# Pinning ScalarE's activation-table sets by hand in a two-stack transformer kernel on one Trainium2 core

### What does this kernel compute?

```python
def rms_norm(x, g):
    return x * lax.rsqrt(jnp.mean(x * x, -1, keepdims=True) + EPS) * g
# first stack, per block (2 of them)
h = rms_norm(x, g_norm1) * (1 + sc1) + sh1
q_lat, kv_lat, k_rope, q_sb, k_sb, v_sb, gate_mla, gate_sb = split(h @ w_in + b_in)
q, k = rms_norm(heads of rms_norm(q_lat) @ w_uq), rms_norm(heads of rms_norm(kv_lat) @ w_ukv, k_rope)
y_mla = causal_softmax_attention(rope(q), rope(k), v)          # exp
y_sb = stick_breaking_attention(q_sb, k_sb, v_sb)              # log_sigmoid, cumsum, exp
x = x + gt1 * (sigmoid(gate_mla) * (y_mla @ w_mla) + sigmoid(gate_sb) * (y_sb @ w_sb)) @ w_out
h = rms_norm(x, g_norm2) * (1 + sc2) + sh2
a, v = split(causal_conv(h @ w_up)); x = x + gt2 * ((silu(a) * v) @ w_down)
# second stack, per layer (2 of them): two attentions of 8 heads with RMS-normed q and k,
# a short convolution, three sigmoid gates, then 16 experts that choose their tokens
x = x + gt1 * (sum of sigmoid(gate_i) * (branch_i @ w_i)) @ w_out
aff = softmax(h2 @ w_router); gate, idx = top_k(aff, 32 of 256 tokens for each expert)
y_e = (silu(h2[idx] @ w_g) * (h2[idx] @ w_u)) @ w_d;  x = x + gt2 * scatter_add(y_e * gate)
```

### Which lines change?

The program names the sets itself. `natural_log_exp_and_others` holds the logarithm and the exponential; `sigmoid_and_others` holds the sigmoid. ACT loads the first (`logs_and_exps`) ahead of the loops, ahead of each wait that stands before a norm, and at the ends of phases; it loads the second (`sigmoids`) behind the root of the second norm, behind the router's exponential, and ahead of the second gate of the first stack. The first stack's first gate (`gates` 0) comes while exponentials are still to follow. It is now moved out of its bank with its bias added (Identity), and its sigmoid is taken in place, once the second set is loaded, by one added activation of 128x512 numbers; DVE waits for that one (`first_gate`) at its first merge. Loads that the program doesn't name are still put in by the tool chain.

```diff
@@ names and counts: first_gate is added to PER["b1"] and to the list of semaphores
+            def logs_and_exps():
+                nc.scalar.preload_act_table_set("natural_log_exp_and_others")
+
+            def sigmoids():
+                nc.scalar.preload_act_table_set("sigmoid_and_others")
...
-                    bank = R.bank("gates", t)
-                    A(sig1[:, t % 2, 0:T], bank[:, 0:T], ACT.Sigmoid, bias=q1("b_gm", t))
-                    A(sig1[:, t % 2, T:512], bank[:, T:512], ACT.Sigmoid, bias=q1("b_gs", t)).then_inc(*R.freed("gates", t))
+                    bank, func = R.bank("gates", t), ACT.Sigmoid if t else ACT.Identity
+                    A(sig1[:, t % 2, 0:T], bank[:, 0:T], func, bias=q1("b_gm", t))
+                    A(sig1[:, t % 2, T:512], bank[:, T:512], func, bias=q1("b_gs", t)).then_inc(*R.freed("gates", t))
 
                 for job, i in mla_heads():
                     if job == "gates":
+                        if i == 1:
+                            sigmoids()
+                            act.wait_ge(*R.evac("gates", 0))
+                            A(sig1[:, 0], sig1[:, 0], ACT.Sigmoid).then_inc(*first_gate.inc())
                         both_gates(i)
...
                 for t in range(2, KT):
                     both_gates(t)
+                logs_and_exps()
                 act.wait_ge(*R.evac("out", KT - 1))
                 squares(T)
                 act.wait_ge(*R.evac("ss2"))
                 root(ms[:, 0], rs[:, 0], ms[:, 2])
+                sigmoids()
                 shifts(24, T)
...
+                logs_and_exps()
                 act.wait_ge(*hid_ready.take(3))
                 act.wait_ge(*R.evac("down", KT - 1))
...
                 act.wait_ge(*logits_ready.take())
                 A(lg[:, 0:nt // P], lg[:, 0:nt // P], ACT.Exp).then_inc(*probs_ready.inc())
+                sigmoids()
                 for i in range(2 * nt // P):
...
                 for t in range(KT):
                     if b == "c" or t >= 2:
                         gate(b, t, nt)
+                logs_and_exps()
                 act.wait_ge(*R.evac("br" + b, KT - 1))
...
             act.wait_ge(par_in, 32)
+            logs_and_exps()
             with act.Fori(0, 2) as L:
...
                 R.phase(f"e{layer}", GROUPS - 1)
+                logs_and_exps()
                 act.wait_ge(*R.evac("scat", KT - 1))
...
                     dve.wait_ge(*R.full("br", t))
-                    dve.wait_ge(*R.evac("gates", t))
+                    dve.wait_ge(*(R.evac("gates", t) if t else first_gate.take()))
```

More of the change, by code:

```diff
@@ L210 @@
         "softplus_ready": 1, "lat_ready": 1, "q_scaled": 1, "k_scaled": 1, "q_ready": 1, "k_ready": 1,
-        "top_ready": 8, "probs_normed": 8, "merged_ready": 8, "hid_ready": 22,
+        "top_ready": 8, "probs_normed": 8, "merged_ready": 8, "hid_ready": 22, "first_gate": 1,
     },
@@ L498, in two_stacks @@
                  "angle_ready", "rows_ready", "picked_ready", "egate_ready", "logits_ready", "affinities_ready",
-                 "slots_ready", "qb_moved")
+                 "slots_ready", "qb_moved", "first_gate")
         (sq_ready, root_ready, h_scaled, h_ready, act_step, dve_step, log_ready, softplus_ready,
@@ L502, in two_stacks @@
          merged_ready, conv_ready, gate_ready, hid_ready, c_ready, product_done, angle_ready, rows_ready, picked_ready,
-         egate_ready, logits_ready, affinities_ready, slots_ready, qb_moved) = [book.semaphore(n) for n in names]
+         egate_ready, logits_ready, affinities_ready, slots_ready, qb_moved, first_gate) = [book.semaphore(n) for n in names]
         c_in, const_in, par_in, x_in, second_in, pos_in, out_done = [ctx.enter_context(nc.semaphore(n)) for n in (
```

### Where does the old version spend its time?

How to read it: one execution, slowest core, us unless ns; L and a number is a source line. 1 busy time by engine, 2 the same in 40 slices (tenths; PEclk the granted TensorE clock), 3 DMA queues, 4 the chain that set the end, 5 groups by cost and what they waited for, 6 DMA issues and landing times.

```text
span 3115.3 us, 29192 instructions
## 1 busy us (share of the span) xinstructions
PE 2769.7 (89%) x11360; PEld 1699.1 (55%) x11360; DVE 1057.2 (34%) x2374; ACT 653.8 (21%) x1252; POOL 2.9 (0%) x8
## 2 busy tenths in 40 slices
PE   5899998999999889899997888988878997888787
PEld 4687887778888434344444432432546686333232
DVE  6512651531660255655251210110255623011011
ACT  2421211321210453240001111111362301000000
POOL 0000000000000000000000000000000000000000
PEclk8999999999999989889998899999989898999999
DMA  8514564605555110403323699999521463999998
GB/s 355 244 54 162 225 247 150 270 30 224 192 216 197 54 54 1 171 19 155 115 105 139 258 427 429 429 428 429 214 81 63 181 243 135 378 428 429 429 428 346
DMA packets 51499, 711.32 MB, mean 228 GB/s; under 512 B 5507, under 2 KB 7827, under 8 KB 8389
## 3 DMA queue, kind: packets, MB, share of 16 engines
q1 hardware_dynamic: 50886, 708.00, 55.3%
q0 software_dynamic: 512, 1.93, 0.2%
HBM read 708.85 MB, written 1.05 MB: 228 GB/s over the span
## 4 chain that ended last, share of the span: by engine, by line
PE 66%; DMA 21%; DVE 7%; ACT 4%; issue 3%; SPq 0%; DVEq 0%; PEldq 0%; ACTq 0%
PE bank L561 65%; DMA ring<-weights 20%; PE bank L560 2%; DVE ring L1295 1%; ACT L1032 1%; DVE work L1320 1%; DVE work L1321 1%; ACT work L1032 0%; ACT work L1033 0%; DVE X L1339 0%; DVE work L1315 0%; DVE small L1497 0%; DVE work L1514 0%; ACT h L1026 0%; DVE work L1377 0%
## 5 line engine op out<-in xcount | busy, mean ns | idle before, releaser
L561 PE MATMUL bank<-h,ring 128*128 128x256 f32 (+1 forms) x3840 | 1032.3, 429 | 54.1 <-ACT h L1039 45.7
L561 PEld LDWEIGHTS bank<-h,ring 128*128 128x128 f32 x3840 | 742.4, 194 | 327.5 <-issue 197.0
L561 PE MATMUL bank<-ring,work 128*64 128x512 f32 x3072 | 690.1, 596 | 132.6 <-DMA ring<-weights 129.9
L561 PEld LDWEIGHTS bank<-ring,work 128*64 128x64 f32 x3072 | 214.2, 137 | 581.9 <-issue 415.9
L561 PE MATMUL bank<-work,ring 128*128 128x256 f32 (+1 forms) x1728 | 452.1, 419 | 3.2 <-issue 3.2
L561 PEld LDWEIGHTS bank<-work,ring 128*128 128x128 f32 x1728 | 327.8, 190 | 116.9 <-issue 80.8
L561 PE MATMUL bank<-work 128*128 (+5 forms) x1312 | 287.2, 420 | 21.4 <-issue 5.9
L1632 DVE TENSOR_TENSOR work<-bank,work 128x512 f32<-128x512 f32 x32 | 22.1, 691 | 648.4 <-ACT work L1217 648.4
L561 PEld LDWEIGHTS bank<-work 128*128 128x128 f32 (+2 forms) x1312 | 177.9, 197 | 117.1 <-issue 76.8
L1295 DVE SCALAR_TENSOR_TENSOR ring<-ring,crow 128x1024 f32<-128x1024 f32 x192 | 228.1, 1220 | 0.3
L1339 DVE SCALAR_TENSOR_TENSOR X<-bank,mod,X 128x256 f32<-128x256 f32 x152 | 68.1, 482 | 250.1 <-PE bank L561 249.5
(11 more groups left out here) (162 smaller groups left out, 1430.7 us busy)
## 6 DMA issues: line engine op xcount, KB each, us to landing
ring<-weights SPq DMA_DIRECT2D x336, 2048.0 KB, 20.0
X<-x_cols SPq DMA_DIRECT2D x1, 1024.0 KB, 18.2
X<-x_cols POOLq DMA_DIRECT2D x1, 1024.0 KB, 19.1
out<-X SPq DMA_DIRECT2D x1, 1024.0 KB, 4.8
cst<-const SPq DMA_DIRECT2D x1, 914.0 KB, 5.0
cst<-const POOLq DMA_DIRECT2D x1, 640.0 KB, 24.5
pars<-par SPq DMA_DIRECT2D x1, 275.0 KB
work<-positions POOLq DMA_DIRECT2D x1, 128.0 KB, 7.6
```

The source lines that it names most:

```text
L561: nc.tensor.matmul(o, l, r, start=start, stop=stop)
```

### What were the times without the change?

| | |
|---|---|
| median of 3 runs | 3118.06 us (3115.67 to 3124.12) |
| the profiled execution | 3117.14 us, of which 3115.3 us is the span from the first to the last instruction |
| PE busy | 2769.7 us, 89% of the span |
| DVE busy | 1057.2 us, 34% |
| ACT busy | 653.8 us, 21% |
| weights moved | 711.32 MB, 228 GB/s on average |
| TensorE's granted clock | 0.954 of full speed on average |

### What did the forecast say?

PE holds 66% of the chain and weight transfers 21%, so ACT's loads count only where PE waits. Sum 1.28 + 2.26 + 6.6 + 2.56 + 6.64 + 14.94 = 34.28, from 3117.14 to 3082.8 us; range 3069 to 3094.

### What happened to the run time?

The edit saved 1.5% of the run time.

The changed kernel takes 3071.86 us in the median of 4 runs (3068.07 to 3072.34), the kernel before 3117.85 beside it (4 runs, 3115.67 to 3124.12): a ratio of 0.9847 with a 95% interval of 0.983 to 0.9864. That is 46.0 us, where 34.3 were forecast; the time lies in the range, near its lower end. It lies outside the bounds of the prediction's own sum, 3074 to 3091, and inside the 3066 to 3074 of its first rival, the clock.

The account below looks back on a forecast made before the run.

Parts of the forecast that it names:

- the prediction's own sum: Whole kernel: the phases' terms sum to 34.28 us gained, 3082.8 us, bounds 3074 to 3091, chance 0.70.
- first rival: Behind norm waits PE runs at half clock; shorter waits spare three to six such stretches: 3066 to 3074, chance 0.12.
- What a load on the way is worth: Each load PE waits for costs 1.28 us, without the skill page's further 1380 ns of drain.
- First norms of the first stack: First block loses one load, 1.28; second block gains 0.98 at DVE's loop start plus 1.28 for the exponential's load, 2.26.
- Head norms: First stack's softplus and q and k heads: PE's waits of 0.98 and 2.30 go, 3.3 a block, 6.6 both.
- Second norms: First stack: exponential's load goes, 1.28 a block, 2.56; added sigmoid load fits ACT's idle 1.47 with 0.19 to spare.
- `d0`: Second stack: first norm 1.28, last two head tiles 3.5, second attention 0.58, second norm 1.28; sum 6.64.
- `d1`: Second stack: head tiles 11.8 (5.0, 1.7, 5.1), first norm 1.28, second attention 0.58, second norm 1.28; sum 14.94.
- the one on the last two tiles: End of `d1`'s head tiles, PE idle: two waits like the 4.62 shown lose 2.56 each, 5.1.
- the four tiles before: `d1` head tiles: four waits of 1.26 go and PE's own work, 4.58 a tile, becomes the bound: 5.0.
- Experts and added loads at nothing: Eight expert loads hidden by weight transfers, 0; loads around convolution, behind router's exponential and ahead of shifts hidden, first gate 0.
- the lower ends of the terms: All terms at their lower end, with the added loads uncovered: about 24 us gained, 3093.

Follow-up runs that it names:

- the one with the waits filled: The run called two loads, plus 2 and 5 useless products in PE's two waits ahead of the first scores of each block: 3076.85 us.
- one load: Changed kernel with one load put back between logarithm and exponential of the k heads' root, in both first-stack blocks: 3079.76 us.
- two loads: As one load, with a second load between the exponential and the square in each block, four in all: 3084.89 us.

### Why was the prediction right, and which steps were off?

*What a load on the way is worth: 1.28, no drain.* Right, by the earlier trace rows and by the run with loads in the tiles.

*First norms of the first stack, 1.28 and 2.26.* Right in the main: PE's wait falls by 1.4 in the first block (15.82 to 14.39) and by 1.27 and 0.65 in the second (3.21 to 1.94, 5.12 to 4.47), 1.9 for 2.26; DVE's loop start caps the second, as the step said.

*Head norms, 3.3 a block.* Right in the sum of the waits, 3.2 in each block, and in part by luck. The softplus's wait of 0.98 goes as reckoned, but the wait of 2.30, which was to come near zero, keeps 1.12. What fills the sum is a wait of 1.09 for ACT ahead of the product before the scores, which the step did not name. Before and after, first block:

```profile
148.22 2.88 PE L561 MATMUL bank<-work,X 128*128 128x256 f32 x16 [1.09 <-ACT work L1074]
144.93 2.78 PE L561 MATMUL bank<-work,X 128*128 128x256 f32 x16
```

What the step left out is behind them: the scores, at half clock for a stretch before and at full clock after, 3.2 more in each block. This is the largest miss, 6.5 of the 11.7 that separate 34.3 from 46.0, and the two runs with loads and the one with the waits filled show it.

*Second norms, 1.28 a block.* Right in waits (1.28 each); the work behind is another 1.0 shorter in each block. The added load fits with 0.17 to spare, where 0.19 was reckoned.

*`d0`, 6.64.* The first norm 1.28, the tail 3.0 for 3.5, the second attention 0.7 for 0.58; at the second norm the wait for the logits falls from 12.74 to 11.46. Waits of the router's work behind it account for another 1.7, of which 0.7 is given back by work at a different clock. Near enough.

*`d1`, 14.94.* Waits 11.8; that the phase's total, 15.3, is so near is luck, since 3.5 of it is work. The mis-sized step is the one on the last two tiles, "lose 2.56 each: 5.1". They lost 1.30 and 1.28. The logarithm's load begins as soon as ACT is done with the root of the tile before, and ends before DVE has formed the mean; the kernel before had ACT idle 1.95 ahead of that logarithm, as this timeline of the last tile in the kernel before shows; the prediction did not read it there. The run with that load alone confirms it.

```profile
2310.47 1.28 ACT L1031 ACT_TABLE_LOAD   x1
...
2313.70 0.42 ACT L1031 ACTIVATE work<-work 128x256 f32<-128x256 f32 x1 [1.95 <-DVE work L1315]
2314.13 1.28 ACT L1032 ACT_TABLE_LOAD   x1
```
The same slip does not matter in the four tiles before, where PE's own work caps the gain; 5.0 was right, and the cycle fell to 4.3 instead of 4.58, as PE's small products now run on without a break.

*Experts and added loads at nothing.* Right: `e0` 0.0, the first gate 0, the pair around the convolution 0. One sum is off without consequence: the lower ends of the terms come to 25.0, and with the second stack's added loads uncovered, 5.1, to 19.9, not to about 24; the time came out at the other end.

So the waits were forecast at 34.3 and measured at 32.6. The first rival, the clock, was not a rival but came on top: about 10.3 of the 12.2 of shorter work, for the 9 to 17 that it was priced at. Given a chance of 0.12, it is what brought the time below the sum's own bounds; the range held because it had been drawn to take in half of it. The reason against it in the prediction, that the long waits remain waits, holds in the main for the norms (1.0 behind each second norm) and missed the shorter waits of 2.30: at 1.12, without the loads, the scores behind them ran at full clock in this trace.

The remaining 1.2 of 46.0 lies between spans and medians of single runs and is not explained.

### What carries over to other kernels?

Ask of every table load not whether ACT is busy but whether the input of the next function has arrived when the load ends: the load between two functions of one dependent chain counts whole, the one ahead of the chain was mostly hidden here by the sum that the chain waits for, and counted only by what it outlasts that. Price a wait of PE together with the work behind it: here two loads of 1.28 cost 7.9, most of it in work at half clock behind them. Where PE must wait for a norm, products that nobody needs, sized to end just before the wait does, gave nearly half as much again as the change under study; products that end late take it back.

### What was not expected of the hardware?

Of the blocks of the first stack in the kernels run with this place unaltered by a fill, the scores ran at a granted clock of 0.50 for a while behind a wait of 2.30 in six of six (the kernel before, one load, two loads), and behind a wait of 1.12 to 1.28 in three of sixteen (the traces of the other kernels). The same program place with the same wait can go either way, so a saving in the clock is a matter of odds for each execution and not of a fixed sum: in the run with loads ahead of the exponentials in the tiles, the first block's scores were 3.2 longer than in the changed kernel though nothing was altered there. A stretch of the second attention of `d0` that no run altered (from 1298.59 on in the changed kernel) does the same: it takes 44.4 to 44.5 in seven of the twelve traces, the kernel before and the changed one among them, and 39.9 to 40.1 in the other five, with less of it at half clock. A few us between two single runs can be this alone. The Trainium skill, "TensorE: Matmul & The Clock Gate", section "HAM oscillation — how this bites in real kernels", tells of a kernel whose waits between tiles let the clock fall each time, and advises to reorder the loop so that PE stays warm, that is, at full clock; the runs agree, with the numbers above, and add that useless products do it as well.
